# Stick-breaking attention on one core: where in TensorE's order the two heads' weights are transposed

### What does this kernel compute?

```python
def _stick_breaking_attend(q, k, v, q_pos, k_pos):
    z = jnp.einsum('bqhd,bkhd->bhqk', q, k).astype(jnp.float32) * (SB_HEAD_DIM ** -0.5)
    visible = (k_pos[None, :] < q_pos[:, None])[None, None]
    log_beta = jax.nn.log_sigmoid(z)
    log_keep = jnp.where(visible, jax.nn.log_sigmoid(-z), 0.0)
    suffix = lax.cumsum(log_keep, axis=3, reverse=True)
    suffix = jnp.concatenate([suffix[..., 1:], jnp.zeros_like(suffix[..., :1])], axis=-1)
    weights = jnp.where(visible, jnp.exp(log_beta + suffix), 0.0)
    return jnp.einsum('bhqk,bkhd->bqhd', weights.astype(v.dtype), v)

def _stick_breaking_mixer(h, w_qkv, w_o, k_past, v_past):
    q, k, v = jnp.split(h @ w_qkv, 3, axis=-1)
    ...
```

### Which lines change?

TensorE's order in a pair changes; no instruction is added or removed, and the other engines' programs stay the same. Before, the fills 0, 1, 2 came first, then both heads' transposes, then the fills 3, 4, 5, 8. Now the first head's transposes stand between fills 1 and 2, and the second head's between fills 3 and 4. This holds for the 7 pairs that have a next pair; the last pair is as it was.

```diff
         def attend(p, more):
             scores(p)
             if more:
-                for f in range(3):
+                for f in range(2):
                     project(p + 1, f)
                 turn_w(p, 0)
+                for f in (2, 3):
+                    project(p + 1, f)
                 turn_w(p, 1)
-                for f in (3, 4, 5, 8):
+                for f in (4, 5, 8):
                     project(p + 1, f)
                 values(p)
                 for f in (6, 7):
```

### What did one profiled run look like?

How to read it: one execution, slowest core, us unless ns; L and a number is a source line. 1 busy time by engine, 2 the same in 40 slices (tenths; PEclk the granted TensorE clock), 3 DMA queues, 4 the chain that set the end, 5 groups by cost and what they waited for, 6 DMA issues and landing times.

```text
span 808.0 us, 13378 instructions
## 1 busy us (share of the span) xinstructions
PE 755.4 (93%) x4212; PEld 568.8 (70%) x4213; DVE 559.0 (69%) x735; ACT 417.8 (52%) x487; POOL 67.5 (8%) x95
## 2 busy tenths in 40 slices
PE   2899999999999999699988899999999999999987
PEld 0467878778787877478855677777778777777632
DVE  0295573846557373965668878888878888888587
ACT  5333242333414233823445677777777777777503
POOL 3000000000000001620006700000000000000140
PEclk9889999999999999899989999999999999999989
DMA  8946295957849595510088898587999999997563
GB/s 312 351 148 196 97 342 154 348 152 269 251 174 354 145 343 200 172 31 1 1 329 347 332 381 330 230 337 286 380 393 388 400 392 396 409 397 260 193 234 130
DMA packets 95996, 213.85 MB, mean 265 GB/s; under 512 B 4635, under 2 KB 55899, under 8 KB 89828
## 3 DMA queue, kind: packets, MB, share of 16 engines
q1 hardware_dynamic: 90644, 194.16, 66.0%
q0 software_dynamic: 2880, 10.49, 3.5%
q10 hardware_dynamic: 2448, 8.91, 2.7%
HBM read 181.56 MB, written 44.56 MB: 280 GB/s over the span
## 4 chain that ended last, share of the span: by engine, by line
PE 82%; DVE 7%; DMA 4%; issue 2%; ACT 2%; POOL 1%; ACTq 1%; SPq 0%; DVEq 0%; POOLq 0%
PE z L1171 37%; PE fill_ps L1878 20%; PE z L1878 7%; PE z L1135 5%; DMA ada_w<-in_ada_w 2%; PE z L1919 2%; PE z L1270 2%; PE z L1790 2%; PE fill_ps L1796 2%; PE fill_ps L1171 1%; POOL slots_in L558 1%; PE fill_ps L1135 1%; PE fill_ps L1303 1%; PE fill_ps L1790 1%; DVE o_lo L1720 1%
## 5 line engine op out<-in xcount | busy, mean ns | idle before, releaser
L525 DVE TENSOR_TENSOR w_lo<-exp_w,w_hi 128x1024 fp32r<-128x1024 f32 x192 | 223.2, 1217 | 51.7 <-ACT w_hi L521 51.5
L521 ACT ACTIVATE w_hi<-exp_w 128x1024 fp32r (+1 forms) x192 | 196.1, 1055 | 57.2 <-PE z L1171 40.8
L1171 PE MATMUL z<-w_hi,x_slotT_hi 128*128 128x512 f32 x288 | 122.1, 424 | 3.3 <-ACT x_slotT_hi L748 1.3
L1171 PE MATMUL z<-w_lo,x_slotT_hi 128*128 128x512 f32 x288 | 113.4, 394 | 0.0
L1171 PE MATMUL z<-w_hi,x_slotT_lo 128*128 128x512 f32 x288 | 90.7, 396 | 0.1
L1878 PE MATMUL fill_ps<-h_hi,wp_hi 128*128 128x512 f32 x192 | 77.6, 404 | 1.5 <-DVE h_lo L1660 1.5
L1878 PE MATMUL fill_ps<-h_lo,wp_hi 128*128 128x512 f32 x192 | 77.1, 402 | 0.0
L1878 PE MATMUL fill_ps<-h_hi,wp_lo 128*128 128x512 f32 x192 | 76.6, 399 | 0.0
L1594 ACT ACTIVATE ew_w<-z 128x1536 f32<-128x1536 f32 x16 | 22.5, 1452 | 89.5 <-PE z L1919 89.5
L1171 PEld LDWEIGHTS z<-w_hi,x_slotT_hi 128*128 128x128 f32 x288 | 54.2, 188 | 20.5 <-issue 5.5
L1171 PEld LDWEIGHTS z<-w_lo,x_slotT_hi 128*128 128x128 f32 x288 | 54.2, 188 | 14.9 <-issue 3.8
(11 more groups left out here) (328 smaller groups left out, 1247.7 us busy)
## 6 DMA issues: line engine op xcount, KB each, us to landing
exp_w<-in_exp_w_gate SPq DMA_DIRECT2D x18, 2048.0 KB
exp_w<-in_exp_w_up SPq DMA_DIRECT2D x18, 2048.0 KB
exp_w<-in_exp_w_down SPq DMA_DIRECT2D x17, 2048.0 KB
ada_w<-in_ada_w SPq DMA_DIRECT2D x12, 2048.0 KB, 11.4
slots_in<-zeros SPq DMA_DIRECT2D x7, 2048.0 KB, 13.0
w_pair<-in_sb_w_qkv SPq DMA_DIRECT2D x24, 512.0 KB, 5.3
slots_out<-y_slot ACTq DMA_DIRECT2D x17, 512.0 KB, 9.9
x_slot<-slots_in SPq DMA_DIRECT2D x16, 512.0 KB, 9.9
```

Of the source, the lines that this page charges most:

```text
L521: act.activation(w_hi[:, u % RING, :].unsqueeze(1), raw_unit(b, u), ACT.Copy).then_inc(hi_ready, 1)
L525: dve.tensor_tensor(w_lo[:, u % RING, :].unsqueeze(1), raw_unit(b, u), w_hi[:, u % RING, :].bitcast(F32).unsqueeze(1), ALU.subtract).then_ ...
L1171: return pe.matmul(out, lhsT, rhs, start=start, stop=stop, skip_group_check=True)
```

### How fast was the old version?

| | |
|---|---|
| device time, median of 3 | 806.66 us (806.48 to 807.0) |
| profiled execution, own time | 809.8 us |
| its span in the trace | 808.0 us |
| granted TensorE clock, mean | 0.977 of full speed |
| busy: PE, DVE, ACT | 755.4 us (93%), 559.0 us (69%), 417.8 us (52%) |
| the chain of work that ended last | PE 82%, DVE 7%, DMA 4%, others 2% or less each |

### What did the forecast say?

The prediction took TensorE to bound the kernel around the change. It summed 0.68 + 0.2 - 0.33 = 0.55 us per pair, 3.9 us over 7 pairs, less 1.7 us once, to 2.2 us slower: 808.9 us, range 806.0 to 811.2 us.

### Did it help?

Change in run time: +0.55%.

The kernel with the changed order takes 811.68 us (median of 6 runs, 809.68 to 813.57) against 806.83 us before (median of 6, 806.48 to 808.33). The ratio is 1.0055, with a 95% interval of 1.0039 to 1.0071: 3.1 to 5.7 us slower, some 4.4. The forecast was slower by 2.2 us, 806.0 to 811.2 us.

A forecast was written before the change was run, and what follows sets the result against it.

The forecast's parts named there:

- TensorE bounds this stage and a wait in its order moves the end: Around the changed order: TensorE runs almost without waits, its work stays the same, so an added or removed wait moves the end.
- fill 8 waits 0.68 us per pair: At fill 8: due at 0.81 us, it waits some 0.68 us more for ScalarE's copy of the second head, done at 1.49.
- the wait ahead of fill 5 goes, worth 0.33 us: Before fill 5: its wait for the copy of fill 3 goes, gaining 0.33 us per pair.
- the first head's transposes come just in time: Behind fill 1: VectorE was idle under 0.4 us before fill 1 ended, so the transposes cost an estimated 0.1 us per pair.
- one more change between matmuls of different shape: In TensorE's order in each pair: one more change of matmul form, estimated at 0.1 us.
- the prediction's sum for a pair: Per pair: 0.68 + 0.2 - 0.33 = 0.55 us longer, over 7 pairs 3.9 us more.
- the first pair is like the others: First pair: counted among the 7 pairs at the same 0.55 us each, with no term of its own.
- the last pair gives 1.7 us back: Last pair's scores: output weights land earlier, shortening ScalarE's 1.9 us wait for them; 1.7 us taken back once.
- The strongest way to the other side: At fill 8: its wait stays hidden, gaining 7 x 0.33 and 1.7 us, about 802.7 us; chance of faster 0.12.

### Why the prediction had the direction and not the size

The main cause is the second head's new place. The order in front of the product with the values ends with fills 4, 5 and 8, all short transposes for the next pair. Fill 8 needs ScalarE's copy of the second head, and the new order leaves only the eight transposes of fills 4 and 5 between that head and fill 8. In each of the 7 pairs that have a next pair TensorE waits there, 0.67 us by the profile, 0.73 counted from the time at which fill 8 was due. The wait that the change removes ahead of fill 5 gives 0.33 us back. So fill 8 starts 0.40 us later behind fill 4 than before, the product with the values another 0.06 later behind fill 8, and the whole pair became 0.44 us longer, 3.1 us over 7 pairs. Shown: with that head's transposes moved alone, the pair's period (from its scores to the next pair's) was 35.66 us, with the full change 35.67, before 35.23; and with them one fill later still, the wait grew to 1.10 us and the period to 36.12.

The product with the values, next in the order behind fill 8, needs the same copy by the code. So the wait belongs to the copy, and another place for fill 8 alone would move it to that product; this wasn't tried. The Trainium skill says in "PSUM — Partial Sum Buffer", section "Engine vs sequencer instructions", that TensorE's matmuls start in program order. The trace agrees with that (the product starts 0.37 us after fill 8), but no run here tests it, since the product itself waits for the copy.

The rest is the first pair: it became 2.00 us longer and the other six 0.44 each, so about 1.6 us more (1.56).

Step by step, as the prediction put it:

- That TensorE bounds this stage and a wait in its order moves the end: right. The attention became 4.65 us longer between the first and the last pair's scores, and the kernel 3.1 to 5.7 us slower.
- That fill 8 waits 0.68 us per pair: right but for 0.05 us. The prediction counted from when fill 8 was due, and so counted the wait is 0.73 (1.71 us from fill 4's start, less 2 x 0.49 for fills 4 and 5). It had left out the 0.05 us from the end of the copy to TensorE's start (316.88 to 316.93). The method held: the copy's end behind the transposes, from a pair in which nothing stood between, less what the fills in between take.
- That the wait ahead of fill 5 goes, worth 0.33 us: right.
- That the first head's transposes come just in time, and that this and one more change between matmuls of different shape cost 0.2 us per pair, both estimates: too much for the ordinary pair. Moved alone, they lengthened it by 0.02 us. With this the prediction's sum for a pair was 0.55 us and the measured one 0.44; over 7 pairs that is 0.8 us too much, which by luck hid part of the two errors that follow.
- That the first pair is like the others: this step failed. The prediction had read one pair's timeline and multiplied by 7. In the first pair ScalarE is late: it waits for the second pair's weights to arrive, converts them and loads its table before it starts the sigmoids, 5.66 us behind the start of the scores against 4.05 in an ordinary pair. So VectorE's product is late by the same 1.6 us, TensorE waited 1.33 us for it, and the pair became 1.56 us longer than the change makes the others. The trace of before held the difference: in the first pair VectorE went from the product to its copy of fill 1 without a wait, in the others it waited about 0.35 us for the fill. The rows that the prediction went by begin at 100 us, behind that point, so they hold the other 6 pairs alone. Before the change fill 2 covered the lateness.
- That the last pair gives 1.7 us back, as the output weights land earlier: this step failed too, and it was the larger error. The weights did land in time, and ScalarE's wait of 1.93 us for them vanished, but the sigmoids behind it waited for the scores in both kernels (1.35 us before, 2.70 after). From the scores to the transposes it took 14.23 and 14.24 us, so nothing came back. The wait lay off the path, and the rows did not say what released the sigmoids.

The forecast was 7 x 0.55 - 1.7 = 2.2 us. With the measured terms it is 7 x 0.44 + 1.56 = 4.6, which is what the traces show, and it lies within the 3.1 to 5.7 us of the runs. The strongest way to the other side, that fill 8's wait would stay hidden, did not come about: it is in all 7 pairs.

What stays open is how often the first pair pays its 1.6 us. With the first head moved alone the kernel was 1.0 to 3.1 us slower, and with the first pair left in the old order 0.9 to 3.2 us. Both fit the first pair's part, and neither gives its size. That ScalarE's late start is behind it is read from the chain of waits in the trace; starting the first sigmoids earlier wasn't tried.

### What carries over to other kernels?

When work of an engine that sets the pace is moved, measure each wait from its producer to its consumer and count what still stands between them: here a copy done 1.5 us behind its transposes, with 0.8 us of work to cover it. A term that is multiplied by the number of rounds has to be looked up in the first and the last round too, where other work can delay the same producers: here the first round was 1.6 us off, and rows cut to a window that began at 100 us left out just that round. A wait that goes away gives time back only if the next step wasn't waiting for something else that ends later.

### What did the runs show of the hardware?

In three of the six traces (those of the second head moved alone, the first head moved alone, and the first pair in the old order) TensorE's granted clock fell to half in the first pair's scores. Windows of the first of these; behind each stretch's busy times stand the granted clock, the share of DMA time and GB/s:

```profile
70.00:72.00 2.00, 0.49 (x2) 0.30 (x4) 1.46 (x5) 0.63 (x1) 0.00 (x0) 1.00 1.19 305
72.00:74.00 2.00, 2.00 (x8) 1.04 (x6) 1.23 (x1) 1.32 (x2) 0.00 (x0) 0.51 1.17 291
74.00:76.00 2.00, 2.00 (x30) 1.54 (x34) 1.23 (x1) 1.04 (x2) 0.00 (x0) 0.64 1.20 306
76.00:78.00 2.00, 2.00 (x43) 1.54 (x28) 1.43 (x2) 1.97 (x3) 0.00 (x0) 1.00 1.04 403
```

Ahead of it TensorE had been idle for 1.52 us. The kernel with the second head one fill later had the same idle time and kept its clock:

```profile
72.00:74.00 2.00, 2.00 (x20) 1.37 (x16) 1.24 (x2) 1.20 (x2) 0.00 (x0) 1.00 1.21 290
```

At half clock (1.2 instead of 2.4 GHz) the scores' first 20 matmuls took 4.33 us instead of 2.65, so an execution that meets this starts its first fill some 1.7 us later. The work up to there is the same in all six kernels and three of them kept the clock, which points to the execution and not to the edits; what decides it stays open. Of the three that lost it only the kernel with the first head moved alone has the early transposes in its first pair, and there it hid their wait. How many of the timed runs met it the traces don't say.
